# Sums of squares on TensorE, and an output product with its feature halves on 128 partitions

## The diff under test

TensorE sums the 16 squared tiles itself, with 32 products ahead of the stream, and VectorE adds none. In the output product each tile of the contraction is multiplied twice, with the two halves of a chunk's 512 features, so that the two halves of the partitions hold different features and no partial sums; x, the gates, `final_g` and the output have the same layout of 128 x 4 x 256. A small matrix (`twins`) joins the two halves' sums of squares on TensorE. ScalarE scales and stores the first two chunks, VectorE the last two. A root of a constant is taken ahead of each place in which the root function's table is needed.

```diff
-for _k in range(KT):
-    plan(_k // 4, "square", _k)
-plan(5, "rms")
+plan(0, "rms")
...
+SQS = 4
...
                 for k in (2 * a, 2 * a + 1):
-                    if kind == "wo" and k % 4 == 0:
-                        pe.wait_ge(tb_free, TB_NO["m_T", k // 4] + 1)
+                    if kind == "wo":
+
+                        if k % 4 == 0:
+                            pe.wait_ge(tb_free, TB_NO["m_T", k // 4] + 1)
+                        for half in range(2):
+                            col = k % 2 * N + half * HALF
+                            ins_ = mm(ps[OWN * half:OWN * half + OWN, bank, 0:HALF], m_F[:, k, :], raw[:, slot(u), col:col + HALF],
+                                      start=k == 0, stop=k == KT - 1)
+                        continue
...
+            pe.wait_ge(const_made, 1)
+            for k in range(KT):
+                pe.wait_ge(squared, k + 1)
+                mm(ps[:, 0, :], ones[:, :], sq[:, k % SQS, 0:N], start=k == 0, stop=k == KT - 1)
+                mm(ps[:, 1, 0:CTX], ones[:, :], sq[:, k % SQS, N:TOK], start=k == 0, stop=k == KT - 1).then_inc(sq_summed, 1)
...
-                        pe.wait_ge(sq_added, KT)
-                        pe.wait_ge(const_made, 1)
-                        mm(ps[:, 0, :], ones[:, :], sq_sum[:, 0:N], start=True, stop=True)
-                        mm(ps[:, 1, 0:CTX], ones[:, :], sq_sum[:, N:TOK], start=True, stop=True).then_inc(sq_summed, 1)
...
+                    elif stage == "y_sum":
+                        pe.wait_ge(y_sq, i + 1)
+                        pe.wait_ge(late_in, 48)
+                        mm(ps[:, 0, 0:1], twins[:, :], out_ms[:, i:i + 1], start=i == 0, stop=i == 3).then_inc(y_sum, 1)
...
+            act.activation(root, eps_c, ACT.Sqrt)
             load_bias(0)
+
+            for k in range(KT):
+                act.wait_ge(x_in[k // 4], 32)
+                if k >= SQS:
+                    act.wait_ge(sq_summed, k - SQS + 1)
+                act.activation(sq[:, k % SQS, 0:REST], x_rest[:, k, :], ACT.Square)
+                act.activation(sq[:, k % SQS, REST:TOK], x_main[:, k, :], ACT.Square).then_inc(squared, 1)
...
+                        if i == 3:
+                            act.activation(root, eps_c, ACT.Sqrt)
...
+            act.wait_ge(y_sum, 4)
+            act.activation(out_rstd, ps[:, 0, 0:1], ACT.Sqrt, scale=1.0 / D, bias=eps_c).then_inc(y_root, 1)
+            act.wait_ge(y_rstd, 1)
+            act.wait_ge(y_scaled, 1)
+            act.activation(x_own[:, 0:2, :], x_own[:, 0:2, :], ACT.Copy, scale=out_rstd).then_inc(y_copied, 1)
+            act.wait_ge(y_copied, 1)
+            act.dma_start(out_d[:, 0:2, :], x_own[:, 0:2, :]).then_inc(stored, 16)
...
-                        edge(tt(y_add[:, 0, :], ps[0:OWN, b, :], gate_bc[:, cols], ALU.mult))
-                        tt(y_add[:, 1, :], ps[64:P, b, :], gate_bc[:, cols], ALU.mult).then_inc(y_read, 1)
+                        tt(y_out[:, :], ps[:, b, 0:HALF], gate_bc[:, i, :], ALU.mult).then_inc(y_read, 1)
                         dve.wait_ge(y_read, i + 1)
-                        n = edge(tt(x_own[:, cols], x_own[:, cols], y_add[:, 0, :], ALU.add))
-                        after(n)
-                        tt(x_own[:, cols], x_own[:, cols], y_add[:, 1, :], ALU.add).then_inc(y_added, 1)
+                        tt(x_own[:, i, :], x_own[:, i, :], y_out[:, :], ALU.add).then_inc(y_added, 1)
+                        if i == 2:
+
+                            dve.wait_ge(y_sq, 2)
+                            tt(x_own[:, 0:2, :], x_own[:, 0:2, :], fin_g[:, 0:2, :], ALU.mult).then_inc(y_scaled, 1)
...
-            for i in range(4):
-                cols = slice(i * N, i * N + N)
-                stt(x_own[:, cols], x_own[:, cols], out_ms[:, 4:5], fin_g[:, cols], ALU.mult, ALU.mult).then_inc(y_final, 1)
+            stt(x_own[:, 2:4, :], x_own[:, 2:4, :], out_rstd, fin_g[:, 2:4, :], ALU.mult, ALU.mult).then_inc(y_final, 1)
```

More of the change, by code:

```diff
@@ L233 @@
     plan(last_unit("wo", _n), "wo_out", _n, act=3 * (_n < 3), dve=_n < 3)
+    plan(last_unit("wo", _n) + 6 * (_n < 3), "y_sum", _n)
 TB_STAGES = ("v_T", "ckv_F", "swa_probs", "qn_T", "qpe_T", "swa_values", "qabs", "mla_probs", "mla_out", "gate_bc", "m_T")
@@ L300, in build @@
         own = at("own", 74.75, [P, KT, OWN])
-        gate_bc = at("gate_bc", 74.75, [OWN, D])
+        gate_bc = at("gate_bc", 74.75, [P, 4, HALF])
         rest_hi = at("rest_hi", 82.75, [P, KT, REST], F32R)
@@ L332, in build @@
         pT_lo = at("pT_lo", 166.75, [P, KB_MLA, HEADS * OWN], F32R)
-        x_own = at("x_own", 98.75, [OWN, D])
-        fin_g = at("fin_g", 106.75, [OWN, D])
+        x_own = at("x_own", 98.75, [P, 4, HALF])
+        fin_g = at("fin_g", 106.75, [P, 4, HALF])
+        twins = at("twins", 110.75, [P, P])
+        y_out = at("y_out", 111.75, [P, HALF])
         y_add = at("y_add", 114.75, [OWN, 2, N])
@@ L338, in build @@
         B0 = 178.75
-        sq = at("sq", B0, [P, 2, TOK])
-        sq_sum = at("sq_sum", B0 + 6, [P, TOK])
-        rstd = at("rstd", B0 + 9, [P, TOK])
+        sq = at("sq", B0, [P, SQS, TOK])
+        rstd = at("rstd", B0 + 12, [P, TOK])
         ckv = at("ckv", B0, [P, KB_MLA, RANK])
@@ L387, in build @@
         row_sum = small[:, 237:239]
-        out_ms = small[0:OWN, 239:244]
+        out_ms = small[:, 239:243]
+        out_rstd = small[:, 243:244]
+        root = small[:, 244:245]
         silu_c = small[:, 196:228].rearrange("p (k v) -> p k v", v=2)
@@ L410, in build @@
         const_made, silu_exp, silu_made, silu_ready = sems("const_made silu_exp silu_made silu_ready")
-        squared, sq_added, sq_summed, x_root, x_rstd, scale_ready = sems("squared sq_added sq_summed x_root x_rstd scale_ready")
+        squared, sq_summed, x_root, x_rstd, scale_ready = sems("squared sq_summed x_root x_rstd scale_ready")
         row_ready, col_ready, col_out, x_normed, rest_normed = sems("row_ready col_ready col_out x_normed rest_normed")
@@ L427, in build @@
             "mla_scores mla_negmax mla_exp mla_prob ckv_T_hi_done ckv_T_ready mla_lat lat_out")
-        gate_made, wb_read, wa_read, merged, y_read, y_added, y_sq, y_sum, y_root, y_final = sems(
-            "gate_made wb_read wa_read merged y_read y_added y_sq y_sum y_root y_final")
+        gate_made, wb_read, wa_read, merged, y_read, y_added, y_scaled, y_sq, y_sum, y_root, y_rstd, y_copied, y_final = sems(
+            "gate_made wb_read wa_read merged y_read y_added y_scaled y_sq y_sum y_root y_rstd y_copied y_final")
         def parts_of(u):
@@ L510, in _ @@
                     sp.dma_start(dst, ins[name]).then_inc(const_in, 16)
[L511 to L514, removed]
+            sp.wait_ge(y_final, 1)
+            sp.dma_start(out_d[:, 2:4, :], x_own[:, 2:4, :]).then_inc(stored, 16)
+            sp.wait_ge(stored, 2 * 16)
         @block.gpsimd
@@ L699, in _ @@
                 for stage, i in PE_AT.get(u, ()):
-                    if stage == "rms":
-                        pe.wait_ge(sq_added, KT)
-                        pe.wait_ge(const_made, 1)
-                        mm(ps[:, 0, :], ones[:, :], sq_sum[:, 0:N], start=True, stop=True)
-                        mm(ps[:, 1, 0:CTX], ones[:, :], sq_sum[:, N:TOK], start=True, stop=True).then_inc(sq_summed, 1)
-                    elif stage == "kpe_piece":
+                    if stage == "kpe_piece":
                         if i == 0:
@@ L822, in _ @@
                         for j in range(4):
-                            ins_ = transpose(tb[0:OWN, j * P:j * P + P], gate_wide[:, 4 * i + j, :], ident[:, :])
+                            ins_ = mm(tb[OWN * (j // 2):OWN * (j // 2) + OWN, j % 2 * P:j % 2 * P + P], gate_wide[:, 4 * i + j, :], ident[:, :], start=True, stop=True)
                         ins_.then_inc(tb_full, 1)
@@ L856, in _ @@
             act.activation(silu_e, cT, ACT.Exp, scale=-1.0).then_inc(silu_exp, 1)
+            act.wait_ge(const_made, 1)
+            act.activation(root, eps_c, ACT.Sqrt)
             load_bias(0)
+            for k in range(KT):
[4 more added lines that the diff above has]
+                act.activation(sq[:, k % SQS, REST:TOK], x_main[:, k, :], ACT.Square).then_inc(squared, 1)
             for u in range(U_END):
@@ L862, in _ @@
                         split_hi(i)
[L863 to L868, removed]
                     elif stage == "rms":
-                        act.wait_ge(sq_summed, 1)
+                        act.wait_ge(sq_summed, KT)
                         act.activation(rstd[:, 0:N], ps[:, 0, :], ACT.Sqrt, scale=1.0 / D, bias=eps_c).then_inc(x_root, 1)
@@ L1017, in _ @@
                         act.wait_ge(tb_free, TB_NO["mla_out", 0] + 1)
-                        act.dma_start(x_own[:, :], ins["x_own"]).then_inc(late_in, 16)
-                        act.dma_start(fin_g[:, :], ins["final_g"]).then_inc(late_in, 16)
+                        act.dma_start(x_own[:, :, :], ins["x_own"]).then_inc(late_in, 16)
```

(51 more changed lines are left out.)

## The program it belongs to

```python
def _rmsnorm(x, g):
    return x * lax.rsqrt(jnp.mean(x * x, axis=-1, keepdims=True) + EPS) * g

shift, scale, gate = jnp.split(s_c @ w_ada + b_ada, 3, axis=-1)
h   = _rmsnorm(x,   norm_g) * (1 + scale)   + shift      # 512 tokens x 2048
h_c = _rmsnorm(ctx, norm_g) * (1 + scale_c) + shift_c    # 256 tokens x 2048
out = mixers(h, h_c) @ w_o                               # 2048 x 2048
x = x + gate * out
return _rmsnorm(x, final_g)
```

## Baseline

| what | before |
|---|---|
| time, median of 2 runs (lowest, highest) | 582.15 us (580.38, 583.93) |
| time of the profiled execution, and span of its slowest core | 582.48 us, 580.9 us |
| TensorE, VectorE, ScalarE busy | 492.6, 252.9, 125.2 us |
| chain that ended last: TensorE, DMA, VectorE | 68%, 13%, 8% |
| 12 to 36 us: TensorE busy, DMA share | 1.03 us, 0.98 |
| 53 to 58 us: TensorE busy, DMA share | 2.65 us of 5, 0.98 |
| 104 to 175 us: TensorE busy, DMA share, GB/s | 71.00 us of 71, 1.00, 330 |
| 540 to 555 us: TensorE busy, DMA share, GB/s | 10.29 us of 15, 1.00, 332 |
| 570 to 581 us: TensorE busy, DMA share | 0.00 us, 0.20 |

### Profiler output for the unedited kernel

How to read it: one execution, slowest core, us unless ns; L and a number is a source line. 1 busy time by engine, 2 the same in 40 slices (tenths; PEclk the granted TensorE clock), 3 DMA queues, 4 the chain that set the end, 5 groups by cost and what they waited for, 6 DMA issues and landing times.

```text
span 580.9 us, 9004 instructions; the slowest of 8 cores (572.5 to 580.9 us)
## 1 busy us (share of the span) xinstructions
PE 492.6 (85%) x2992; PEld 272.6 (47%) x2992; DVE 252.9 (44%) x428; ACT 125.2 (22%) x252; POOL 59.5 (10%) x69
## 2 busy tenths in 40 slices
PE   0036799999999899999998998899999998997671
PEld 0002566556658477667734553446654554331110
DVE  1635445555425331342365364854447005663113
ACT  2622222322213220211122242322123000000001
POOL 0001334443310120111100000000000000000000
PEclk9998799999999999999998698989999999989997
DMA  7999999999998598779999999999769999999991
GB/s 207 308 304 332 337 311 340 337 321 335 332 326 309 211 302 279 227 252 295 308 327 345 321 330 342 333 311 276 287 227 319 341 295 335 270 353 339 338 355 39
DMA packets 47819, 175.06 MB, mean 301 GB/s; under 512 B 5728, under 2 KB 6048, under 8 KB 46880
## 3 DMA queue, kind: packets, MB, share of 16 engines
q1 hardware_dynamic: 46128, 167.28, 87.7%
q10 hardware_dynamic: 1648, 7.21, 4.3%
HBM read 173.95 MB, written 0.52 MB: 300 GB/s over the span
## 4 chain that ended last, share of the span: by engine, by line
PE 68%; DMA 13%; DVE 8%; issue 4%; SPq 4%; ACT 2%; DVEq 0%; ACTq 0%; POOL 0%; POOLq 0%
PE ps L567 20%; PE ps L590 13%; DMA raw<-in_stream 11%; PE ps L551 7%; PE ps L615 5%; PE ps L616 4%; SPq L497 3%; PE ps L670 3%; PE ps L681 3%; PE ps L603 2%; PE ps L795 2%; DMA bias_bc<-in_bias_bc 2%; PE ps L723 1%; PE ps L815 1%; PE ps L653 1%
## 5 line engine op out<-in xcount | busy, mean ns | idle before, releaser
L567 PE MATMUL ps<-raw,own 128*64 128x512 f32 x480 | 121.3, 630 | 0.0
L551 PE MATMUL ps<-raw,small 128*2 128x256 f32 x768 | 57.0, 404 | 40.4 <-DMA raw<-in_stream 37.8
L590 PE MATMUL ps<-w,main_hi 128*128 128x512 f32 x160 | 53.7, 417 | 0.0
L567 PEld LDWEIGHTS ps<-raw,own 128*64 128x64 f32 x480 | 30.4, 141 | 48.7 <-issue 46.5
L551 PEld LDWEIGHTS ps<-raw,small 128*2 128x2 f32 x768 | 14.2, 84 | 69.2 <-issue 61.5
L523 POOL TENSOR_TENSOR w<-raw,w 128x448 fp32r<-128x448 f32 x17 | 27.2, 1599 | 180.3 <-ACT w L847 180.3
L567 PE MATMUL ps<-raw,m_F 128*64 128x512 f32 x128 | 34.7, 616 | 12.6 <-DMA raw<-in_stream 11.9
L615 PE MATMUL ps<-main_hi,w 128*128 128x320 f32 x128 | 37.8, 318 | 1.1 <-DVE w L1045 1.1
L1052 DVE TENSOR_TENSOR zT<-ps,bias_bc 64x512 f32<-64x512 f32 x15 | 10.2, 680 | 57.1 <-PE ps L567 39.8
L616 PE MATMUL ps<-main_hi,w 128*128 128x256 f32 x128 | 35.0, 281 | 0.0
L590 PEld LDWEIGHTS ps<-w,main_hi 128*128 128x128 f32 x160 | 27.9, 190 | 15.0 <-issue 10.5
(11 more groups left out here) (231 smaller groups left out, 786.0 us busy)
## 6 DMA issues: line engine op xcount, KB each, us to landing
raw<-in_stream SPq DMA_DIRECT2D x303, 512.0 KB, 13.8
x_main<-in_x_main SPq DMA_DIRECT2D x4, 1280.0 KB, 15.0
w_uk<-in_w_uk ACTq DMA_DIRECT2D x1, 2048.0 KB, 13.3
w_uv<-in_w_uv ACTq DMA_DIRECT2D x1, 2048.0 KB, 13.0
bias_bc<-in_bias_bc ACTq DMA_DIRECT2D x15, 128.0 KB, 7.2
x_rest<-in_x_rest SPq DMA_DIRECT2D x4, 256.0 KB, 17.9
turns<-in_turns SPq DMA_DIRECT2D x1, 512.0 KB, 11.4
kv_rows<-in_kv_rows SPq DMA_DIRECT2D x1, 512.0 KB, 10.4
```

What stands on the lines that cost most here:

```text
L551: ins_ = mm(ps[32 * k:32 * k + 2, bank, 0:HALF], silu_c[:, 4 * a + k, :], raw[:, slot(u), k * HALF:k * HALF + HALF], start=a == 0, stop=a ...
L567: ins_ = mm(ps[row:row + OWN, bank, :], tokens[:, k, :], raw[:, slot(u), k % 2 * N:k % 2 * N + N], start=k < 2, stop=k >= 2 * UNITS_OF[kin ...
L590: ins_ = mm(ps[:, t, :], x, parts_of(u)[:, w_part, k % 2 * N:k % 2 * N + N], start=k == 0 and n == 0, stop=k == KT - 1 and n == 2)
```

## Timing with the edit

The kernel now needs 0.91% less time.

The kernel after takes 0.9909 times the time of the kernel before, 95% interval 0.9881 to 0.9937: on 582.15 us that is 5.3 us less (3.7 to 6.9). The forecast was 10 us less, 572.0 us (567 to 578). The median of 21 runs of the kernel after is 579.50 us (572.89 to 626.51); 20 runs of the kernel before beside them had 584.38 us (580.38 to 618.47). The profiled execution took 579.64 us; its slowest core spans 578.1 us.

The account below looks back on a forecast made before the run. The prediction took one chain of small steps at each end to set the time while the matmul stream waits: 582.15 less 5 at the start and 5.4 at the end gives 572.0 us, range 567 to 578.

Parts of the forecast that it names:

- an earlier start of the dense stage would be kept: Dense stage, 104 to 175 us: TensorE busy all the time, so the start's about 5 us was expected to be kept.
- reciprocals 5 us earlier: Start: with TensorE summing the squares, the reciprocals start near 45 instead of 50.26, about 5 us gained.
- sums that were to end at 39 to 43 us: Start: 3.1 us a tile at the slow level, 1.4 at the fast; first two to four tiles slow.
- From there to the reciprocals: Start, after the sums: first shift row of four units, a copy and a transposition, some 3.5 us before the reciprocals.
- The end: From 569.46 to 580.9 us, pure chain: shorter evictions, table load and scaling together save about 5.4 us.
- The evictions with their adds: End: four evictions and adds on 64 partitions become two of half the width, saving 2.1 us.
- the load of the root function's table: End: the table load leaves the chain, saving 1.28 us.
- The scaling: End: four pieces, 2.73 us, become one of about 0.75 on each of two engines, saving 2.0 us.
- TensorE at its slow level through all the sums, 593 us: Start: 16 tiles take 50 us, dense stage some 16 us late, 593 us; chance of a slower kernel 0.04.

## Review

### Why the prediction was wrong, step by step

**The main cause of the measured outcome.** The kernel is 5.3 us faster because the chain behind the last output matmul is shorter: 7.40 us instead of 12.31 as a mean of 8 cores, 4.9 us. With that half of the change alone the tail was 7.39 us and the kernel 3.4 us faster (1.1 to 5.7). The start adds next to nothing: 5.3 - 4.9 leaves 0.4 us (-1.2 to 2.0). The spans of all 8 cores say the same: as means over the executions 576.4 us before, 571.7 with the end alone and 572.3 with the whole change.

**The step that failed: an earlier start of the dense stage would be kept, since TensorE is busy all the time from 104 to 175 us.** The prediction named the full DMA engines in the same sentence and gave them no price. TensorE and DMA were both full there (share 1.00, 330 GB/s), and TensorE ran behind the stream because it started late. Before the change unit 21 of the weight stream lay in its buffer for 4.5 us from its landing to the end of its use; after it 2.6 us, while it landed only 0.6 us earlier (68.2 us instead of 68.8; means of 8 cores). Starting TensorE earlier used up that stock and made the stream the limit. After the change TensorE waits 2.44 us for stream units between 56 and 176 us, before it 0.00. Some 1.6 us of these waits lie between 66 and 76 us, ahead of the stretch that the prediction looked at: from 104 to 175 us TensorE is busy 70.3 to 71.0 us of 71 after the change too, so that stretch could not show them. Of the 3.6 us by which the first dense product is earlier, 1.4 arrive at the key product, the first product behind the dense stage. That the stream did it was shown by transferring only half of 16 of its units: the changed kernel then had no such wait, reached its key product 5.5 us earlier than the kernel before and was 12.1 us faster (8.0 to 16.1), while the same cut in the kernel before brought nothing (1.0018 times its time). The Trainium skill's "HBM Reference", section "Specifications (TRN2)", gives about 358 GB/s per core as the share when both cores of a domain stream. The traces show less, 328 to 331 GB/s from 54 to 171 us at a DMA share of 0.99 to 1.00 on every core, with and without the change; no run here separates the memory from the DMA engines.

**The size of the start: reciprocals 5 us earlier.** Measured 4.4 as a mean of 8 cores, near enough, but by luck: 50.26 us was said to become 45, and it was 44.85 that became 40.46. Both ends were some 5 us late, and the difference stood. The 50.26 came from a core that was no good example: on the slowest core of the kernel before the last product of the sums started at 47.1 us, on the other seven between 40.0 and 42.1. The slowest core of a page is the one that ended last, not one that is typical at the start. The 45 came from sums that were to end at 39 to 43 us; they ended at 37 as a mean of 8 cores (38.8 on the slowest core of the kernel after), since by its times TensorE reached its fast level within the second or third tile: the first tile took 2.7 us, the second 1.6 to 2.6, nearly all others 1.3. From there to the reciprocals it was 3.5 us, as forecast. They wait for the first shift row, which VectorE takes ahead of them: on the slowest core after the change the root is done at 39.92 us and the reciprocals start at 43.05. Of the 4.4 us another 0.8 went before the dense stage began; on the slowest core TensorE waited 2.26 us for a stream unit at 48.41, and ScalarE's split of the first dense weights 5.5 us for its own.

**The end: 5.4 us was said, 4.9 measured.** The evictions with their adds gave 2.0 us, as forecast 2.1, and the load of the root function's table left the chain with its 1.28 us. The scaling was mis-sized: 2.0 us were booked for four pieces of 2.73 us in all becoming one of 0.75 on each of two engines, but from the start of the scaling to the end of the span 5.3 us became 3.9, a gain of 1.4. Before, the stores of the first pieces were issued while the later ones were still scaled, and 2.6 us were left behind the scaling; after, both stores follow it, and 3.1 us are left. That the stores' overlap makes this difference was not tried by itself. The Trainium skill's "ScalarE: Activation LUTs", section "What ACT_TABLE_LOAD costs", gives some 1283 ns for the load itself; the trace agrees with 1.28 us, and 1.28 is still what it takes now, at 562.76 us, under the matmuls of the output product. The section adds some 1380 ns of drain to every switch of table sets. The trace of the kernel after shows no such time: the instruction ahead of the load ends at 562.74 us, and the root starts at 564.05, 0.01 behind the load's end.

**The rival: TensorE at its slow level through all the sums, 593 us.** It did not come: only the first tile and at most the second were at that level, and nearly all others took 1.3 us.

**What stays open.** The 1.4 us at the key product are not seen at the last output matmul in the profiled execution (564.81 us against 564.27), while with only the start changed 2.0 at the key product were 2.2 at the last output matmul. In the changed kernel they are gone by the end of the key and value products, whose last matmul starts at 288.8 us before and after. The clock granted from 176 to 250 us was 0.948 after the change, against 0.975 before it and 0.975 with only the start changed (means of 8 cores); whether the clock took the lead no run shows. In the output product TensorE waits for the stream again, 12.2 us after the change and 12.7 before, and the last stream unit lands at 564.0 us against 563.6, so it seems that a lead reaches the end only if it brings the stream forward. The cores' spans differ by 13 us within one execution, so a microsecond there is not resolved.

### What to carry to other kernels

Where two resources are both full, the one that started later hides the other; before a late start is repaired, count how much the other one has in stock, over the whole stage and not in its last part alone, because the repair can win little more than that. Here a stream unit lay 1.9 us less after the change (2.6 us instead of 4.5), and 1.4 us of 3.6 were left at the end of the stage. Price a chain at the very end by itself: nothing behind it can take the gain back, so the tail's 4.9 us were there in the spans (4.8 with that half alone, as a mean of the cores), while 4.4 us at the start were 1.4 a hundred microseconds later. For a stage near the start look at all cores, as the slowest one may have been an exception just there.

### What the runs showed of the hardware

Three things were not expected. First, the granted clock of a stretch did not show the slow level of the first matmuls here. The windows of the kernel after (TensorE's and its weight loads' busy time first, then VectorE, ScalarE, GpSimd, granted clock, DMA share, GB/s):

```profile
12.00:36.00 24.00, 20.01 (x56) 11.46 (x57) 0.00 (x0) 13.76 (x32) 0.00 (x0) 1.00 0.98 303
...
45.00:48.00 3.00, 0.76 (x8) 0.14 (x8) 3.00 (x3) 1.04 (x1) 0.22 (x1) 0.62 0.99 337
48.00:50.00 2.00, 1.03 (x8) 0.14 (x8) 2.00 (x3) 0.37 (x1) 2.00 (x3) 0.50 1.00 344
```

From 12 to 36 us it reads 1.00, though the first pair took 2.05 us and the third 1.02. From 48 to 50 us it reads 0.50, the lower of the two levels (1.2 GHz), just after TensorE had worked 0.76 us of 3, and eight matmuls that took 0.61 us at 64.56 took 1.03 there.

Second, splitting the output product's columns cost TensorE no busy time: its 256 matmuls of 256 columns were busy for 34.6 us, the 128 of 512 columns before them 34.7, on the slowest core of each kernel. Third, in the dense stage the granted clock was 0.99 as a mean of 8 cores after the change and 0.97 before it, and the changed kernel's stage, once free of waits, took 113.4 us instead of 115.1, at 1.00. What raised the clock was not tried.
